# w_out prepared under the chunks, four out banks, fewer operand sums, shared down splits, and a new order of token tiles in a hybrid decoder layer

**Profiler page.** How to read it: one execution, slowest core, us unless ns; L and a number is a source line. 1 busy time by engine, 2 the same in 40 slices (tenths; PEclk the granted TensorE clock), 3 DMA queues, 4 the chain that set the end, 5 groups by cost and what they waited for, 6 DMA issues and landing times.

```text
span 1484.9 us, 17874 instructions
## 1 busy us (share of the span) xinstructions
PE 1369.9 (92%) x6747; PEld 1144.0 (77%) x6747; DVE 688.9 (46%) x942; ACT 558.1 (38%) x740; POOL 788.7 (53%) x533
## 2 busy tenths in 40 slices
PE   3899999999978999979995999999999989997997
PEld 3477877878768999976874888888888878886886
DVE  2825244261647666524586655555555540013004
ACT  3225445271631221215353444444444443224221
POOL 4357758675753111213247655566566559656660
PEclk9999999999979999979997999999999999999999
DMA  8142424234220000111101333222223347443511
GB/s 332 27 128 66 118 71 109 76 83 113 71 72 1 2 0 0 56 66 48 29 11 47 85 85 83 77 78 77 81 77 83 85 156 269 156 128 128 184 43 57
DMA packets 137416, 128.40 MB, mean 86 GB/s; under 512 B 7423, under 2 KB 114188, under 8 KB 137356
## 3 DMA queue, kind: packets, MB, share of 16 engines
q1 hardware_dynamic: 137356, 127.60, 28.4%
HBM read 111.85 MB, written 15.74 MB: 86 GB/s over the span
## 4 chain that ended last, share of the span: by engine, by line
PE 79%; DVE 9%; ACT 5%; DMA 2%; issue 2%; POOL 1%; SPq 0%; ACTq 0%; DVEq 0%; POOLq 0%
PE ps L1874 21%; PE ps L1875 21%; PE ps L1876 21%; PE ps L2004 5%; PE ps L2023 3%; PE ps L2020 2%; DVE sq_lo L1484 2%; DMA ada_first<-in_ada_w_dram 1%; PE ps L1907 1%; DVE ada_first L1397 1%; DVE sq L1481 1%; DMA x_hi<-in_x_dram 1%; ACT sq L1026 1%; ACT L1026 1%; PE ps L2164 1%
## 5 line engine op out<-in xcount | busy, mean ns | idle before, releaser
L1874 PE MATMUL ps<-h_p,w_units 128*128 128x512 f32 x616 | 241.8, 393 | 16.1 <-POOL h_p L896 9.1
L1875 PE MATMUL ps<-h_p,w_units 128*128 128x512 f32 x616 | 240.9, 391 | 0.0
L1876 PE MATMUL ps<-h_p,w_units 128*128 128x512 f32 x616 | 240.8, 391 | 0.0
L1874 PE MATMUL ps<-h,w_split 128*128 128x512 f32 x448 | 176.4, 394 | 0.0
L1875 PE MATMUL ps<-h,w_split 128*128 128x512 f32 x448 | 175.6, 392 | 0.0
L1876 PE MATMUL ps<-h,w_split 128*128 128x512 f32 x448 | 175.5, 392 | 0.0
L907 POOL TENSOR_TENSOR w_units<-f_units,w_units 128x512 fp32r<-128x512 f32 x88 | 112.9, 1294 | 113.8 <-ACT w_units L1225 47.5
L1874 PE MATMUL ps<-wd_split,ad_split 128*128 128x512 f32 x352 | 139.5, 396 | 12.9 <-DVE x L1845 7.5
L1874 PEld LDWEIGHTS ps<-h_p,w_units 128*128 128x128 f32 x616 | 116.5, 189 | 41.5 <-POOL h_p L896 9.4
L932 POOL TENSOR_TENSOR wd_split<-wd_raw,wd_split 128x1024 fp32r<-128x1024 f32 x44 | 107.6, 2445 | 76.1 <-ACT wd_split L1308 76.1
L1876 PE MATMUL ps<-wd_split,ad_split 128*128 128x512 f32 x352 | 138.8, 394 | 0.0
(11 more groups left out here) (281 smaller groups left out, 2683.6 us busy)
## 6 DMA issues: line engine op xcount, KB each, us to landing
w_up_raw<-in_w_up_dram SPq DMA_DIRECT2D x44, 512.0 KB, 5.5
wd_raw<-in_w_down_dram SPq DMA_DIRECT2D x44, 512.0 KB, 3.7
ada_raw<-in_ada_w_dram SPq DMA_DIRECT2D x32, 512.0 KB, 4.0
w_raw<-in_w_in_dram SPq DMA_DIRECT2D x28, 512.0 KB, 5.2
act_dram<-cg SPq DMA_DIRECT2D x22, 512.0 KB, 3.4
ad_raw<-act_dram SPq DMA_DIRECT2D x44, 256.0 KB, 4.2
ada_first<-in_ada_w_dram SPq DMA_DIRECT2D x4, 2048.0 KB, 17.4
x<-in_x_dram SPq DMA_DIRECT2D x4, 1024.0 KB, 5.8
```

The lines of the kernel that those rows point to most:

```text
L1874: pe.matmul(dst, a_hi, b_hi, start=(first and n == 0), stop=False, skip_group_check=onto)
L1875: pe.matmul(dst, a_hi, b_lo, start=False, stop=False, skip_group_check=onto)
L1876: mm = pe.matmul(dst, a_lo, b_hi, start=False, stop=(last and n == len(pairs) - 1), skip_group_check=onto)
```

**Timings so far.**

| | before |
|---|---|
| time, median of 3 runs | 1485.92 us (1484.13 to 1490.44) |
| the profiled execution's own time | 1486.61 us |
| its span in the trace | 1484.9 us |
| PE busy | 1369.9 us (92%) |
| PEld busy | 1144.0 us (77%) |
| POOL busy | 788.7 us (53%) |
| DVE busy | 688.9 us (46%) |
| ACT busy | 558.1 us (38%) |

**Reference program.**

```python
h = rmsnorm(x, norm1_w) * (1.0 + sc1) + sh1
p = h @ w_in
# ya: 8 short gated conv groups (512 columns); o: 4 gated delta-rule heads of 128, in chunks
o = gated_delta_rule(l2norm(q), l2norm(k), v, g, beta)
o = rmsnorm(o, norm_dn_w) * silu(z)
y = concatenate([ya, yb], axis=-1) @ w_out        # yb = o, flattened
x = x + gt1 * y

h = rmsnorm(x, norm2_w) * (1.0 + sc2) + sh2
gate, up = split(causal_dwconv(h @ w_up, conv_ff_w), 2, axis=-1)      # 2 x 2816 columns
x = x + gt2 * ((silu(gate) * up) @ w_down)
return rmsnorm(x, norm_f_w)
```

**Change tried.**

- `w_out`: all eight raw parts are loaded at once into room beside `h`, and GpSimd multiplies them by the gate under the chunk loop (two ahead of it, two in each of three trips); before, four were gated ahead of the loop and four by VectorE between drains of the output projection. ScalarE's casts 2 to 5 stand among the operations of the last chunk. GpSimd makes low parts 0 to 5, VectorE 6 and 7; of the heads' low parts GpSimd makes two and VectorE two.
- The heads' statistics (squares, matmul with ones, log, exponential) have four buffers in place of two and are done in one run of four heads. The state update of the last chunk is left out.
- The second group of out tiles uses four PSUM banks, not two.
- Token tiles of the second group go in the order 0, 1, 4, 2, 5, 3, 6, 7.
- Late tiles: VectorE modulates four of eight column blocks and ScalarE the other four; six sums in place of eight, against the unsplit operands of the partner tile.
- Down projection: the low parts of the activations move from GpSimd to VectorE, as does the last gate-times-up product; slot 0 is loaded earlier; VectorE drains the first half's eight tiles in one run, and its final rows come later, between down steps.
- Some buffers lie elsewhere in SBUF.

```diff
-        ROWS2 = (0, 1, 2, 3, 4, 5, 6, 7)
+        ROWS2 = (0, 1, 4, 2, 5, 3, 6, 7)
...
-        H_LATE = (7, 3, 6, 5, 4)
+        H_LATE = (3, 7, 6, 5, 4)
...
+        def h_raw(op, i):
+
+            return f_p64[:, i, op - 1, 0, :, :]
+
+        def h11(i):
+
+            return f_last[:, :, :] if i == TH - 1 else h_full(3, i)
...
             sp.wait_ge(s.tile_mm, NH * NPOS)
-            for k in range(AT):
+            for k in range(KT):
                 sp.dma_start(wo_raw_of(k), wout_v[:, k, :].rearrange("p (a n) -> p a n", n=BANK)
-                             ).then_inc(s.wo_raw_in[k % 2], 16)
-
+                             ).then_inc(s.wo_raw_in, 16)
             sp.wait_ge(s.ada_mm, NH)
-            sp.wait_ge(s.gates_moved, 32)
+            sp.wait_ge(s.rows_moved, 32)
             sp.dma_start(gate_row[:, :], gate_dram[0].rearrange("(a n) -> a n", a=1).to_broadcast([P, D])
-                         ).then_inc(s.gates_moved, 16)
+                         ).then_inc(s.rows_moved, 16)
 
             for tt in range(0, TT, 2):
                 sp.wait_ge(*((s.dn_kc, TT) if tt < TH else (s.dn_vc, TT)))
                 sp.dma_start(x2[:, tt:tt + 2, :], x_pairs[:, tt:tt + 2, :]).then_inc(x_in(tt), 16)
-            sp.wait_ge(s.dn_over, 1)
-            for k in range(AT, KT):
-                sp.wait_ge(s.wo_lo, k - 1)
-                sp.dma_start(wo_raw_of(k), wout_v[:, k, :].rearrange("p (a n) -> p a n", n=BANK)
-                             ).then_inc(s.wo_raw_in[k % 2], 16)
-
-            sp.wait_ge(s.out_a_mm, 1)
+            sp.wait_ge(s.out_mm, 2 * TT)
...
+            load_down(0)
             store_act(FT - 2)
-            for n in range(RING):
+            for n in range(1, RING):
                 load_down(n)
...
+            def gate_w_out(k):
+
                 pool.tensor_tensor(wo_raw_of(k), wo_raw_of(k), gate_row[:, :].rearrange("p (a n) -> p a n", n=BANK),
                                    ALU.mult).then_inc(s.wo_gated, 1)
+
+            gate_w_out(0)
+            gate_w_out(1)
             with pool.Fori(0, TT // 2 - 1) as i:
                 dn_a(2 * i + 2, 0)
                 ya_lo(i + 1)
                 dn_a(2 * i + 3, 1)
-            for k in range(AT):
+                gate_w_out(2 * i + 2)
+                gate_w_out(2 * i + 3)
+            for k in range(6):
                 wo_lo(k)
-            for pair in range(2):
-                yb_lo(2 * pair)
-                yb_lo(2 * pair + 1)
-                wo_lo(AT + 2 * pair)
-                wo_lo(AT + 2 * pair + 1)
+            yb_lo(0)
+            yb_lo(1)
...
-                pool.wait_ge(s.down_hi, 2 * n + 2)
-                pool.tensor_tensor(ad_split[slot][:, 1, :], ad_raw[slot][:, :], ad_split[slot][:, 0, :].bitcast(F32),
                                    ALU.subtract).then_inc(s.down_lo, 1)
...
-            for n in range(4):
-                down_lo(n)
-            multiply(FT - 1)
-            for n in range(4, STEPS):
+            for n in range(STEPS):
                 down_lo(n)
...
             wo_hi(2)
-            dn_step(TT + 1, 1, False, False, True)
             wait(s.dn_b, TT * B_STEPS)
             wo_hi(3)
+            act.wait_ge(s.dn_r, TT)
+            act.activation(rr[:, :, :], bank(6, 1, P), ACT.Copy).then_inc(s.dn_rr, 1)
+            wait(s.dn_v, TT)
+            wo_hi(4)
+            act.wait_ge(s.dn_o, TT)
+            act.activation(q_t[:, :, ds((TT - 1) * P, P)], bank(7, 1, P), ACT.Copy).then_inc(s.dn_o_copied, 1)
+            wo_hi(5)
...
+            yb_square(0)
+            yb_square(1)
             wo_hi(6)
+            wait(s.wo_lo, 2)
+            yb_square(2)
+            yb_square(3)
             wo_hi(7)
-
-
-            wait(s.out_a_mm, 1)
-            wait(s.ya_lo, AT)
+            for hd in range(NH):
+                yb_log(hd)
+            for hd in range(NH):
+                yb_inverse(hd)
+            wait(s.wo_lo, 6)
+            wait(s.wo_lo_late, 2)
+            wait(s.yb_rs_used, NH)
+            for hd in range(NH):
+                yb_hi(hd)
...
+            def norm2_late(tt):
+
+                turned = bank(turned_bank(place(tt)), 2, P)
+                wait(s.norm_turned, M2 + place(tt) + 1)
+                for k in range(4, KT):
+                    act.activation(h11(tt - TH)[:, k - 4, :], turned[:, k, :], ACT.Identity,
+                                   scale=scale2[:, k:k + 1], bias=mod[:, SH2 + k:SH2 + k + 1]).then_inc(s.norm_late, 1)
 
             def norm2_stage(tt):
 
+                if tt >= TH:
+                    norm2_late(tt)
...
-                for k in range(KT):
-                    if tt >= TH:
-                        dst = turned[:, k, :] if k < 4 else h_full(3, tt - TH)[:, k - 4, :]
-                    else:
-                        dst = h_full(h_of(tt)[k // 4], tt)[:, k % 4, :]
+                for k in range(KT if tt < TH else 4):
+                    dst = turned[:, k, :] if tt >= TH else h_raw(h_of(tt)[k // 4], tt)[:, k % 4, :]
...
-                done = 8 * i
-                dve.wait_ge(s.norm_hf, M2 + KT * (place(tt) + 1))
-                dve.wait_ge(s.norm_lo, norm2_low(i, 2))
-                dve.tensor_tensor(h_full(7, i), h_full(3, i), first, ALU.subtract).then_inc(s.h_sum, 1)
-                dve.wait_ge(s.h_sum, done + 1)
-                dve.tensor_tensor(first, first, h_hi(1, i).bitcast(F32), ALU.subtract).then_inc(s.h_sum, 1)
+                done = SUM_STEPS * i
+                dve.wait_ge(s.norm_hf, norm2_hf(place(tt) + 1))
+                dve.wait_ge(s.norm_late, 4 * (i + 1))
+                dve.tensor_tensor(h_full(7, i), h11(i), first, ALU.subtract).then_inc(s.h_sum, 1)
+                dve.tensor_tensor(second, first, h_raw(1, i), ALU.subtract).then_inc(s.h_sum, 1)
                 dve.wait_ge(s.h_sum, done + 2)
-                dve.tensor_tensor(second, first, h_low(1, i), ALU.subtract).then_inc(s.h_sum, 1)
-                dve.wait_ge(s.h_sum, done + 3)
                 dve.wait_ge(s.out_mm, 2 * TT + 2 * place(tt) + 2)
-                dve.tensor_tensor(h_full(6, i), h_full(3, i), second, ALU.subtract).then_inc(s.h_sum, 1)
-                dve.tensor_tensor(first, second, h_hi(2, i).bitcast(F32), ALU.add).then_inc(s.h_sum, 1)
-                dve.wait_ge(s.h_sum, done + 5)
-                dve.tensor_tensor(first, first, h_low(2, i), ALU.add).then_inc(s.h_sum, 1)
-                dve.wait_ge(s.h_sum, done + 6)
-                dve.tensor_tensor(h_full(4, i), first, h_full(3, i), ALU.subtract).then_inc(s.h_sum, 1)
+                dve.tensor_tensor(h_full(6, i), h11(i), second, ALU.subtract).then_inc(s.h_sum, 1)
+                dve.tensor_tensor(first, second, h_raw(2, i), ALU.add).then_inc(s.h_sum, 1)
+                dve.wait_ge(s.h_sum, done + 4)
+                dve.tensor_tensor(h_full(4, i), first, h11(i), ALU.subtract).then_inc(s.h_sum, 1)
                 dve.wait_ge(s.norm_hi, norm2_top(tt, 5))
                 dve.tensor_tensor(h_op(5)[:, i, 1, :, :], second, h_hi(5, i).bitcast(F32),
                                   ALU.subtract).then_inc(s.h_sum, 1)
...
-            beside = {1: [(yb, 0)], 2: [(yb, 1)], 4: [(gate_w_out, 4)], 5: [(gate_w_out, 5)], 6: [(gate_w_out, 6)],
-                      7: [(gate_w_out, 7)], 8: [(yb, 2)], 9: [(yb, 3)]}
+            beside = {1: [(wo_lo, 6), (wo_lo, 7)], 3: [(yb, 0), (yb, 1)], 4: [(yb, 2), (yb, 3)],
+                      6: [(yb_lo, 2)], 7: [(yb_lo, 3)]}
...
+            def down_act_lo(n):
+
+                slot = n % RING
+                dve.wait_ge(s.down_hi, 2 * n + 2)
+                dve.tensor_tensor(ad_split[slot][:, 1, :], ad_raw[slot][:, :], ad_split[slot][:, 0, :].bitcast(F32),
+                                  ALU.subtract).then_inc(s.down_act_lo, 1)
+
             for f in range(FT):
                 mlp_tile(f)
+            dve.wait_ge(s.cg_silu, FT)
+            dve.wait_ge(s.cu_conv, FT)
+            dve.tensor_tensor(cg[:, :], cg[:, :], cu[:, :], ALU.mult).then_inc(s.act_ready, 1)
...
-            for tt in range(TH):
-                drain_down(2 * tt)
-                drain_down(2 * tt + 1)
-                if tt:
-                    final_rows(tt - 1)
-            final_rows(TH - 1)
+            for n in range(3, STEPS):
+                down_act_lo(n)
+                if n == FT + 1:
+                    for tile in range(TT):
+                        drain_down(tile)
+                if n >= FT + 4 and n < FT + 4 + TH:
+                    final_rows(n - FT - 4)
...
-                if group == 0:
-                    if n >= 4:
-                        pe.wait_ge(s.x2_out, n - 3)
-                else:
-                    pe.wait_ge(s.x2_out, n - 1)
+                if n >= 4:
+                    pe.wait_ge(s.x2_out, n - 3)
                 if n == 0:
                     pe.wait_ge(s.dn_a, TT * A_STEPS)
                     pe.wait_ge(s.dn_al, TT * 3 * LA)
-                if n % (2 * TT) == 0:
```

(142 more changed lines are left out.)

58 lines of the change are left out of this document (30 added, 28 removed).

**Predicted.** The prediction took TensorE to bound the kernel (busy 1369.9 of 1484.9 us); gains of 8, 10, 4 and 9 us sum to 31 us, less 2 us for new waits, so 1485.9 - 29 = 1457 us, range 1446 to 1470.

**Outcome.** The kernel now needs 1.7% less time.

The changed kernel takes 1460.57 us (median of 4 runs, 1459.42 to 1461.70) against 1485.56 us for the kernel before in the same runs: a ratio of 0.9826, 95% interval 0.9802 to 0.985. It is 25.0 us faster.

What follows compares the result with a forecast made beforehand.

Steps and rivals of the forecast that it cites:

- the output projection: Start of the output projection: waits of 2.8 us (w_out low part) and 2.7 us (squares) go, plus cast and slow matmuls: 8 us.
- the late tiles: Late token tiles, paced by VectorE: four modulations and two sums fewer per tile, order spreads the rest; counted 10 us.
- the start of the down projection: Start of the down projection: 5.2 us wait for wd_split shortened by earlier load and half the splits on VectorE: 4 us.
- the change of token halves: Between token halves: 7.5 us wait behind residual additions goes, plus about 1.5 us of slow matmuls: 9 us.
- new waits: Deduction from the 31 us sum for waits the change might newly cause: 2 us.
- the slow matmuls behind the stall: Change of token halves: slow matmuls going along with the 7.5 us wait, about 1.5 us.
- four small matmuls: Last state update: the only matmuls the prediction said the change touches; no separate time given.
- the spreading of the rest: Late token tiles: the new tile order spreads the VectorE work that remains; within the 10 us, no size of its own.
- TensorE's wait for the split operands (`h_p`): Late token tiles: the 9.1 us wait shrinks but does not vanish, since GpSimd still forms four sums and splits two tiles.
- The way to a slower time: Loop gatings on GpSimd delay chunks some 15 us, VectorE's splits starve down steps: about 1495 us; slower by over 0.5%: 0.03.

**Why the prediction was right in its total and wrong in two of its parts.**

The forecast was 1457 us, from 1446 to 1470; it is 1460.57 us. The sum was 8 us for the output projection, 10 for the late tiles (the token tiles 4 to 7, whose sums VectorE forms for the up projection), 4 for the start of the down projection and 9 for the change of token halves, less 2 us for new waits. The same stages in the two traces gave 10.7, 3.5, -0.2 and 11.2 us. That two terms were too small and two too large, so that the total came out near, is luck.

- **The change of token halves, said 9 us, gave 11.2 us; it is the largest single cause of the outcome, and it is shown.** With VectorE's eight drains in one run and the final rows behind them, and nothing else of the change, the kernel before took 1473.97 in place of 1485.80 us, 11.8 us of the 25, and the down steps of the second half took as long as in the changed kernel (119.6 us, before 130.8 us). The reason given (final rows stood between the drains) was right. The trace adds that it was less the final row's own work than a wait inside it: VectorE stood 13.06 us for ScalarE's square, which was queued behind casts of down slots. What was too small is the term for the slow matmuls behind the stall, said 1.5 us: beside the 7.5 us of waits there were 3.7 us of it.
- **The output projection, said 8 us, gave 10.7 us, and the reasons given (late casts and splits of `w_out`, gated too late) were right.** With two of ScalarE's casts of `w_out` put back behind the last chunk's copies, the changed kernel took 1466.91 us, 6.3 us more, and the 4.6 us by which the output projection had come closer to the chunks were lost again. With VectorE's gating left out of the kernel before, the wait for the heads' squares vanished, the statistics matmuls behind it took 3.59 in place of 5.40 us, and 4.6 us of that stage went. How the rest divides was not tried. The prediction speaks of four small matmuls left out with the last state update; they are eight (1.66 us), and the casts put back cost the same 4.6 us without them.
- **The late token tiles, said 10 us, gave 3.5 us. This step failed.** It took VectorE as the engine that paces, and booked what is taken off VectorE (1.35 us of modulation and two sums of 0.70 us per tile, 11 us in all) as time gained. The window that it read, ten microseconds from 780 us, shows GpSimd busier than VectorE (9.92 against 9.23 us). And the four modulations were not removed, they went to ScalarE, in the middle of the chain of the same tile: VectorE now stood idle 2.92, 2.92, 4.30 and 0.77 us, 10.9 us in all, ahead of its sums. With all modulations back on VectorE the stage, from the first transposition of the second norm to the product of the first up step that needs the last late tile, took 56.97 in place of 61.88 us (61.0 to 63.1 us in three traces with the late tiles as changed), and the kernel 1456.78 us (its interval overlaps that of the changed kernel). So the handover to ScalarE, booked as a gain of 5.4 us, cost 4.9 us; without it the stage is 8.4 us shorter than before the change. How the two fewer sums, the four banks and the earlier last transposition share in these 8.4 us was not tried; the order of the tiles, to which the forecast gave the spreading of the rest, made no difference that the stage shows when put back alone (62.9 us). That TensorE's wait for the split operands (`h_p`) would not vanish was right; that it would shrink was wrong: it was 9.1 us and is 9.4 us. With the modulations back it is 7.6 us, and GpSimd's unbroken 13.8 us of sums and splits behind the last out tile are what is left.
- **The start of the down projection, said 4 us, gave nothing. This step failed too.** The 5.2 us in which TensorE stood there were put down to GpSimd's split of the down weights, because the profile's row names it. But the splits that the first down step needs had ended at 1217.54 us, before TensorE ran out of work at 1218.26 us. TensorE waited for VectorE's addition of the last product, which ended just before TensorE began in both kernels (1223.17 against 1223.43 us before, 1209.25 against 1209.46 us after). Before, it stood behind a convolution that had waited for ScalarE's casts of down slots; after, the earlier load had these casts done in time, but VectorE's two new splits, 5.28 us, were in the way, so TensorE's wait stayed (5.17 and 5.23 us). The prediction foresaw that VectorE would have to finish its splits first, but priced that too low. With the addition put ahead of the convolution in the changed kernel, the wait fell from 5.2 to 2.8 us.
- The way to a slower time, that the gatings under the chunks hold up the recurrence or that VectorE's splits starve the down steps, did not happen: the last chunk's final matmuls start at 662.85 us against 662.54 us before, and TensorE has no wait over 0.3 us between 1300 and 1400 us.

**What to carry to other kernels.**

Before moving an operation to another engine, ask whether anything in the same chain waits for the handover: look at where the moved part stands in the new engine's queue, not only at the busy time that it takes off the old one (here 11 us taken off VectorE came back as 10.9 us of idle time). What waits for a third engine, as a final row waited for ScalarE's square, belongs behind everything in the same queue that the bottleneck waits for; here moving it gave 11.8 us. And where a wait has several conditions, look up when each of them ended before pricing it by the one that the profile names.

**What was not expected of the hardware.**

The same VectorE subtraction, both operands in SBUF, 128x512, took 0.68 us with GpSimd idle (at 1197.44 us in the changed kernel, for one) and a mean of 2.38 us over the 44 down steps, in most of which GpSimd does its own subtractions, 2.50 us on average, beside it; on GpSimd, before the change, its median was 1.30 us. A VectorE addition with one operand in PSUM stayed at 0.69 us while GpSimd worked (at 1205.44 us, beside GpSimd's three subtractions from 1199.77 to 1207.73 us). The Trainium skill, "SBUF — State Buffer", section "Who interferes with whom", says that a VectorE instruction with two SBUF inputs contends with a GpSimd instruction that reads SBUF, and that the pair of ports they share is an exclusive lock. The trace agrees that the two contend, with 5.28 us for two such subtractions beside GpSimd's of 2.4 to 2.65 us; that it is a lock, no run here shows by itself. In the steady down steps this costs nothing, since TensorE has no wait over 0.3 us there; at the start of the down projection it stood in the way.
